# Attention turned back by channel, another order within a mixer period, and early fetches for the second projections

## What was changed

In the mixers the attended values are computed by channel (64 channels of a key head as weights, four heads' probabilities as 512 columns), copied by ScalarE into the score buffer, turned back by four transposes and then scaled. The order of a period changes on TensorE and on VectorE. The score buffer moves behind the arena's weight columns, and the first tile of x for the second projections is fetched into it in the last period. The norm's gains are fetched at the kernel's start; in the projections ScalarE issues its transfers before it works on the first x, and fewer places wait for the constants.

```diff
-            uses += [... ("rwkv", b), ("att", a)] + [("gla1", a)] * 4 + [("ke", a), ("gout", a)]
+            uses += [... ("rwkv", b), ("attT", a)] + [("gla1", a)] * 4 + [("att", a), ("ke", a), ("gout", a)]
...
+                        sp.dma_start(arena[:, HEAD_COLUMNS:HEAD_COLUMNS + D], x1[rows_of(0), :]).then_inc(x_early, 16)
...
                 def attend(n):
                     for j in range(4):
                         pe.wait_ge(S[f"prob{j}_taken"], n + 1)
+                    bank = bank_for("attT", n)
+                    for half in range(0 if n else 1, 2):
+                        for g in range(2):
+                            value = Staged(n - 1 + half).v
+                            last = mm(bank[half_of(g), :], value[:, HEAD * g:HEAD * g + HEAD], pT[:, g::2, half::2, :], start=(half == 0 or n == 0), stop=(half == 1))
+                    last.then_inc(S["attT_done"], 1)
+
+                def turn_attended(n):
+                    pe.wait_ge(S["attT_taken"], n + 1)
                     bank = bank_for("att", n)
-                    for h in range(A_HEADS):
-                        j, e, g = h // 4 + 2 * (h % 4 // 2), h % 2, h // 4
-                        for half in range(0 if n else 1, 2):
-                            value = Staged(n - 1 + half).v
-                            last = mm(bank[:, h * HEAD:(h + 1) * HEAD], pT[:, j, 2 * e + half, :], value[:, HEAD * g:HEAD * g + HEAD], start=(half == 0 or n == 0), stop=(half == 1))
+                    for i in range(4):
+                        last = tr(bank[:, i * P:(i + 1) * P], flat(s[:, 0:2, :])[:, i * P:(i + 1) * P], ident[:, :])
                     last.then_inc(S["att_done"], 1)
...
# TensorE's order in a period
                         start_inverse(a)
-                    if valid(b):
-                        state_products(b, 1)
-                    if valid(a):
                         key_values(a)
                     if valid(o):
                         dense(o, 1)
                     if valid(b):
-                        state_addition(b, 1)
+                        state_products(b, 1)
                     if valid(a):
                         Z(a, 1)
                         scores(a, 1)
+                    if valid(b):
+                        state_addition(b, 1)
+                    if valid(a):
                         XY_products(a, 1)
-                        gla_round(a, 0)
-                        Z(a, 2)
                     if valid(o):
                         dense(o, 2)
                     if valid(a):
+                        Z(a, 2)
+                        gla_round(a, 0)
                         XY_products(a, 2)
...
                         attend(a)
                         Z(a, 5)
-                        gla_round(a, 1)
-                        XY_products(a, 5)
                     if valid(o):
                         dense(o, 4)
                     if valid(a):
+                        gla_round(a, 1)
+                        XY_products(a, 5)
+                        turn_attended(a)
                         turn_ke(a)
-                        update_and_weights(a)
                     if valid(o):
                         dense(o, 5)
                     if valid(a):
+                        update_and_weights(a)
                         gla_out(a)
...
# ScalarE
+                def take_attended(n):
+                    act.wait_ge(S["attT_done"], n + 1)
+                    f(flat(s[:, 0:2, :]), bank_of("attT", n), ACT.Copy).then_inc(S["attT_taken"], 1)
...
                         take_Z(a, 5)
+                        take_attended(a)
                         gla_blocks(a)
...
# VectorE's order in a period
                     if valid(b):
                         next_state(b, 0)
+                    if valid(a):
+                        biased(a, 0)
+                    if valid(b):
                         addition(b, 1)
                     if valid(o - 1):
                         out_sum(o - 1)
-                    if valid(a):
-                        biased(a, 0)
...
-                        attended(a)
                         gla_far(a)
                         join(a, 5)
+                        attended(a)
...
# second projections
-                sp.dma_start(xt[:, :], x1[0:P, :]).then_inc(S["x_loaded"], 16)
...
-                pe.wait_ge(S["early_loaded"], N_WEIGHTS)
...
# ScalarE: g_ch no longer among the loads (fetched at the kernel's start), mb last
-                square_x(0)
-                scale_x(0)
                 wsrc = A["w_in_2"][0].rearrange("(k p) n -> p k n", p=P)
...
                 fetch_weights("zb", C2_ZB, C2_GATES)
-                act.wait_ge(S["early_loaded"], N_WEIGHTS)
+                act.dma_start(early["mb"][:, :], ...).then_inc(S["mb_loaded"], 16)
+                square_x(0)
+                scale_x(0)
                 take_h(0)
...
# VectorE
-                dve.wait_ge(S["early_loaded"], N_WEIGHTS)
...
+                take_h(0)
+                dve.wait_ge(S["early_loaded"], N_WEIGHTS)
                 ch.link(ts(qk_g[:, 8:10, :], qk_g[:, 8:10, :], -1.0, None, ALU.mult))
-                take_h(0)
```

More of the change, by code:

```diff
@@ L456, with mixers @@
 DECAY = float(np.exp(-0.5))
-DENSE_PIECES = 8
-def mixers(nc, A, stage1, x1, arena, arena_loaded, keep, const):
+HEAD_COLUMNS = KD * 1024
+def mixers(nc, A, stage1, x1, arena, arena_loaded, x_early, keep, const):
     ident = const["ident"]
@@ L484, in mixers @@
         kk, kn, pr = (arena[:, 2 * M_END + e * R_W:2 * M_END + (e + 1) * R_W] for e in range(3))
+        s = arena[:, HEAD_COLUMNS:].rearrange("p (h t) -> p h t", h=A_HEADS)
         ys = sb("y", [P, 3, D])
-        s, pT = sb("s", [P, A_HEADS, 2 * P]), sb("pT", [P, 4, 4, P])
+        pT = sb("pT", [P, 4, 4, P])
         am, nm, den = sb("am", [P, A_HEADS]), sb("nm", [P, A_HEADS]), sb("den", [P, A_HEADS])
@@ L530, in mixers @@
             uses += [("score2", a), ("score3", a)] + [("gla0", a)] * 4 + [("cum", p + 2)]
-            uses += [(f"prob{i}", a) for i in range(4)] + [("rwkv", b), ("att", a)] + [("gla1", a)] * 4 + [("ke", a), ("gout", a)]
+            uses += [(f"prob{i}", a) for i in range(4)] + [("rwkv", b), ("attT", a)] + [("gla1", a)] * 4 + [("att", a), ("ke", a), ("gout", a)]
             bank_users += [(name, n) for name, n in uses if valid(n)]
@@ L588, in _ @@
                             sp.wait_ge(S[name], TILES)
+                        sp.dma_start(arena[:, HEAD_COLUMNS:HEAD_COLUMNS + D], x1[rows_of(0), :]).then_inc(x_early, 16)
                         src = A["w_in_2"][0].rearrange("(k p) n -> p k n", p=P)
                         for c in range(0, C2_KI, 512):
-                            sp.dma_start(arena.rearrange("p (k n) -> p k n", k=KD)[:, :, c:c + 512], src[:, :, c:c + 512]).then_inc(arena_loaded, 16)
+                            sp.dma_start(arena[:, 0:HEAD_COLUMNS].rearrange("p (k n) -> p k n", k=KD)[:, :, c:c + 512], src[:, :, c:c + 512]).then_inc(arena_loaded, 16)
                 sp.wait_ge(S["x1_stored"], 16 * TILES)
@@ L1077, in turned_probs @@
                     act.wait_ge(S[f"prob{j}_done"], n + 1)
-                    from_one(act, S["att_done"], n)
+                    from_one(act, S["attT_done"], n)
                     first = 0 if n else 1
                     f(pT[:, j, :, :].rearrange("p (e x) t -> p e x t", x=2)[:, :, first:, :], bank_of(f"prob{j}", n).rearrange("p (e x t) -> p e x t", x=2, t=P)[:, :, first:, :], ACT.Copy).then_inc(S[f"prob{j}_taken"], 1)
+                def take_attended(n):
+                    act.wait_ge(S["attT_done"], n + 1)
+                    f(flat(s[:, 0:2, :]), bank_of("attT", n), ACT.Copy).then_inc(S["attT_taken"], 1)
                 def rwkv_squares(n):
@@ L1255, in biased @@
                         from_one(dve, S["sink_exp"], n)
+                        from_one(dve, S["att_done"], n)
                     first = 0 if n else P
@@ L1293, in turned_probs @@
                     dve.wait_ge(S[f"prob{j}_done"], n + 1)
-                    from_one(dve, S["att_done"], n)
+                    from_one(dve, S["attT_done"], n)
                     first = 0 if n else 1
@@ L1306, in attended @@
                     from_one(dve, S["yt0_done"], n - 2)
-                    tt(heads(ys[:, n % 3, 0:512]), heads(bank_of("att", n)), spread(den[:, :].unsqueeze(2), [P, A_HEADS, HEAD]), ALU.mult).then_inc(S["att_taken"], 1)
+                    by_pair = lambda ap: ap.rearrange("p (g i d) -> p i g d", g=2, d=HEAD)
+                    tt(by_pair(ys[:, n % 3, 0:512]), bank_of("att", n).rearrange("p (i g d) -> p i g d", g=2, d=HEAD),
+                       spread(den[:, :].rearrange("p (g i) -> p i g", g=2).unsqueeze(3), [P, 4, 2, HEAD]), ALU.mult).then_inc(S["att_taken"], 1)
                 def rwkv_centre(n):
@@ L1555, with projections @@
 PLAN = plan()
-EARLY = {"g_ch": [P, KD], "pscale": [P, POOL_GROUPS], "pw": [P, POOL_GROUPS, P], "mb": [P, 16], "qk_g": [P, 10, HEAD],
```

(44 more changed lines are left out.)

## The program it belongs to

```python
s = einsum('bnqhgd,bnkhd->bnhgqk', qb, kb) * D ** -0.5      # band of this block and the one before
s = where(valid, s - slopes * dist, -inf)
p = softmax(concatenate([s, sink], -1), -1)[..., :-1]
o = einsum('bnhgqk,bnkhd->bnqhgd', p, vb)                   # attention of the first block
...
h = rms_norm(x, norm_g[layer]); proj = h @ w_in[layer]      # start of the second block
```

## Baseline

| what | us |
|---|---|
| median of three runs | 4102.6 |
| the profiled execution, its own time | 4097.87 |
| its span | 4096.1 |
| TensorE matmuls busy | 3777.2 (92%) |
| VectorE / ScalarE / GpSimd busy | 1792.8 / 1582.5 / 445.6 |
| `dense` in a row, 16 instructions of 128x512 | 7.13 |
| eight instructions of 128x128 transposes (four transposes) | 1.04 to 1.09 |
| last `dense` product of the mixers begins / ends | 1822.91 / 1830.04 |
| ScalarE's last transfer issue of the start of the projections ends | 1872.94 |
| first product of the second projections begins | 1874.29 |

### Profiler output for the unedited kernel

One profiled execution on the slowest core, in us unless ns is written; L12 is line 12 of the kernel. 1 busy time (PEld: TensorE's weight loads), 2 busy tenths in 40 slices (PEclk: granted clock), 3 DMA queues, 4 the chain that ended last, 5 costly groups with the idle time before them and its releaser, 6 DMA issues. The chain is left out here.

```text
span 4096.1 us, 69868 instructions
## 1 busy us (share of the span) xinstructions
PE 3777.2 (92%) x28696; PEld 2843.1 (69%) x28696; DVE 1792.8 (44%) x4449; ACT 1582.5 (39%) x3575; POOL 445.6 (11%) x695
## 2 busy tenths in 40 slices
PE   6899999995899999977998999999996999999998
PEld 6778888884666666645766777778884656666676
DVE  1111111113666666632366777767665333333322
ACT  0222222222333333311356655777772233333320
POOL 0000000002444444420000000000000000000000
PEclk9999999997999999998999999999998999999999
DMA  7111111113111111123111111412114121111111
GB/s 262 42 47 47 47 47 47 47 43 136 52 67 67 67 67 67 67 86 110 43 44 48 58 54 41 155 60 65 53 66 156 57 73 42 56 46 42 61 62 55
DMA packets 130315, 281.93 MB, mean 69 GB/s; under 512 B 35034, under 2 KB 78700, under 8 KB 122484
## 3 DMA queue, kind: packets, MB, share of 16 engines
q1 hardware_dynamic: 111636, 262.51, 18.1%
q10 hardware_dynamic: 16096, 7.14, 0.7%
q0 software_dynamic: 2304, 8.39, 0.5%
HBM read 181.54 MB, written 96.47 MB: 68 GB/s over the span
## 5 line engine op out<-in xcount | busy, mean ns | idle before, releaser
L2375 ACT ACTIVATE at_pT<-at_bank 128x512 f32<-128x512 f32 (+3 forms) x320 | 154.9, 531 | 614.9 <-PE at_bank L2267 613.6
L284 PEld LDWEIGHTS p_bank<-p_hT,w_in 128*128 128x128 f32 x3328 | 374.1, 192 | 12.1 <-issue 12.1
L284 PE MATMUL p_bank<-p_hT,w_in 128*128 128x128 f32 x3328 | 378.5, 275 | 0.0
L1758 PEld LDWEIGHTS p_bank<-p_hT,w_in_rest 128*128 128x128 f32 x3072 | 348.6, 193 | 31.2 <-issue 17.0
L1758 PE MATMUL p_bank<-p_hT,w_in_rest 128*128 128x128 f32 x3072 | 355.0, 277 | 11.8 <-DVE p_st L2056 11.7
L2393 DVE CUSTOM_DVE_ANT_0 at_s<-at_bank,at_bias 128x512 f32<-128x512 f32 (+3 forms) x320 | 182.7, 608 | 388.3 <-PE at_bank L2254 382.8
L290 PE MATMUL p_bank<-w_in,p_hT 128*128 128x512 f32 (+2 forms) x1024 | 310.5, 461 | 0.0
L1878 ACT ACTIVATE p_r<-p_acc,p_mid 128x384 f32<-128x384 f32 (+13 forms) x224 | 292.6, 1306 | 30.6 <-DVE p_acc L2083 26.4
L1749 PE MATMUL p_bank<-arena,p_hT 128*128 128x512 f32 x512 | 232.8, 608 | 35.8 <-ACT p_hT L1872 27.1
L933 PE MATMUL b_banks<-b_wout,b_yT 128*128 128x512 f32 x512 | 262.0, 644 | 2.8 <-DVE b_r L1342 1.5
L290 PEld LDWEIGHTS p_bank<-w_in,p_hT 128*128 128x128 f32 x1024 | 172.0, 190 | 124.0 <-issue 118.2
(11 more groups left out here) (400 smaller groups left out, 5867.3 us busy)
## 6 DMA issues: line engine op xcount, KB each, us to landing
stage<-p_st SPq DMA_DIRECT2D x16, 1856.0 KB, 6.8
arena<-stage SPq DMA_DIRECT2D x16, 1856.0 KB, 8.0
at_rest<-stage SPq DMA_DIRECT2D x16, 1280.0 KB, 5.8
stage<-p_pr SPq DMA_DIRECT2D x128, 128.0 KB, 1.8
ad_w<-in_ada_w SPq DMA_DIRECT2D x6, 2048.0 KB, 18.9
w_in<-in_w_in SPq DMA_DIRECT2D x8, 1280.0 KB, 9.6
p_xt<-in_x SPq DMA_DIRECT2D x16, 512.0 KB, 7.2
b_x<-in_x SPq DMA_DIRECT2D x16, 512.0 KB, 3.3
```

The lines of the kernel that those rows point to most:

```text
L284: last = mm(out, w_in[:, k, c:c + P], hT[:, k, 1:P + 1], start=(k == 0), stop=(k == KD - 1))
L1758: last = mm(bank[:, m * P:(m + 1) * P], weights(k, c + m * P, c + (m + 1) * P), hTs[:, n % 2, k, :], start=(k == 0), stop=(k == KD - 1))
```

## Timing with the edit

Change in run time: +0.42%.

The changed kernel takes 4118.01 us (median of five runs, 4116.93 to 4123.73) against 4099.88 us for the kernel before, timed beside it: a ratio of 1.0042, 95% interval 1.0027 to 1.0056. It is slower by about 18 us. The two profiled executions differ alike, 4115.4 us of span against 4096.1.

A forecast was written before the change was run, and what follows sets the result against it. TensorE was taken to bound the mixers. Per period 2.2 us of waits plus 0.6 of attention minus 1.4 of bank wait gave 1.4 us, over sixteen periods 22 us, the projections' start 0: 4080 us, range 4045 to 4104.

The forecast's parts named there:

- The step that failed: Mixers: products put behind three TensorE waits win 2.2 of 3.5 us a period; the second Z product waits some 1.3 us.
- the old waits: TensorE's mixer waits per period: 2.15 us for the state, 1.07 for the score banks, 0.27 for the attended values.
- The bank wait: Mixers: turned-back attention waits for the second GLA round's bank, freed by VectorE and ScalarE; some 1.4 us lost a period.
- The attention by channel: Mixers: 32 instructions in 3.79 us become 8 of 512 columns (2.2 us) and a transpose (0.9 us); 0.6 us won a period.
- The start of the projections: Second projections: first x follows ScalarE's 29 us of transfer issues, so its earlier fetch wins 0, give or take 2 us.
- the strongest way to the other side: Halves don't overlap (0.7 us lost a period), bank wait stands, VectorE's chain takes back nearly all 3.5 us: 4125 us; slower 0.15.

## Afterwards

### Why the prediction was wrong

The forecast was 4080 us, 22 us faster; the kernel became 18 us slower. The main cause is one place in the order: TensorE now does the first GLA round behind the second Z product. VectorE cannot read the round's blocks until it is there, the running sums wait 1.8 us a period for the bank that VectorE then frees, and TensorE's clock falls to half behind that wait. With the round put back ahead of the Z product, and nothing else altered, the changed kernel took 4076 us instead of 4118; with that order alone (third output piece, second Z product, first GLA round) in the kernel before, it took 4131 instead of about 4100. By place, 9.5 of the 19.3 us between the two profiles arise in the mixers, 3.3 at the start of the second projections and 6.4 behind it.

- **The step that failed** was that 2.2 of TensorE's 3.5 us of waiting a period would be won by putting other products behind the old waits. The reasoning followed VectorE's chain as far as the second Z product and put 1.3 us of waiting there (1.7 was measured). It did not go one step on: the GLA round stands behind this Z product, VectorE's next work needs the round, and the running sums need the bank that this work frees. That is another 1.8 us. A round of 1.2 us moved behind one wait became a second wait. The three old waits summed to 3.5 us a period and were to become 2.7, with the new wait for a bank counted in; the new ones sum to 5.2. With 1.2 us less work a period that makes the 0.5 us by which the period grew, where 1.4 us less had been forecast.
- **The bank wait** behind the second GLA round was foreseen at 1.4 us, as the price of turning the attention back into that bank, and measured at 1.45, but put down to the wrong part. With the attention head by head and the new order it is there as well; by the two orders the moved fifth output piece makes it, which was not run alone. Putting the transposes behind the next output piece, which covers the wait, gave back only 7 us, since 0.7 us of it a period came up again at the start of the next one.
- **The attention by channel** was sized at 0.6 us a period and won 1.2 on TensorE: eight instructions of 512 columns in 1.94 us and the transposes in 0.6. With the round in its better place it is worth 14 us (4090 without it, 4076 with it). The Trainium skill, TensorEngine Tiling (Array Packing), Key Properties, says that tiles of the array work independently and can load weights and multiply in parallel; the trace agrees, as eight output instructions of 512 columns on the full array take 3.6 us and these eight 1.94.
- **Idle time was priced at its own length.** This made little of the miss, but it hid what the order could win. In the kernel before, TensorE's four output instructions behind the 2.4 us wait for the state take 2.96 us where others take 1.98; in the changed kernel the transposes behind the 1.8 us wait take 1.97 instead of 1.04. The granted clock there is 0.50 of full speed, 1.2 GHz, and 1.00, 2.4 GHz, before and after. Over twelve periods the kernel before has ten such stretches, the changed one twelve, and none is left once the round is moved back and no wait is above 1.5 us. The Trainium skill, TensorE: Matmul & The Clock Gate, What's actually happening, puts it so: "the default state is throttled, and activity releases the throttle"; the trace agrees in that in the changed kernel a half-speed stretch stands behind each of the twelve 1.8 us waits, and full speed comes back while TensorE works on. With the round moved back 1.4 us less waiting made the period 3.0 us shorter. The order thus had the means to win more than was forecast, and lost them at one place.
- **The start of the projections** was forecast at nothing, give or take 2 us. It lost 3.3 us in the changed kernel's profile and 1.3 us with the projections' change alone, because ScalarE issues transfers for some 30 us before it looks at an x that is already there. With x squared and scaled first, together with the transposes moved, that gap was 3.9 us shorter; whether the kernel's time gains by it is not shown.
- **Near by luck.** The forecast named 4125 us as the strongest way to the other side, close to the 4118 that were measured. Of its three conditions two held: the wait for the bank stood, and VectorE's chain took back the whole 3.5 us. The third, halves that do not overlap, did not, so that the nearness is in part luck.

What stays open: from the first product of the second projections to the first product of the last attention, the profiles with the changed projections show 1257.5 to 1263.7 us (six kernels), those with the projections of before 1254.5 and 1256.3. The projections' change alone was not clear of no change in time. Of the 6.4 us that the changed kernel loses behind its first projection product, 5.6 lie in this part, and most of them can be placed: one group of products (weights from `w_in_rest`, 3072 instructions) is busy 360.1 us instead of 355.0, and 357.2 where only the mixers' order was changed; in the six kernels with the changed projections it is 360.1 or more. The other products there take 1.5 us less, and no wait of TensorE differs by more than about 2 us. The group's instructions are not slower as such (median 275 ns in both); more of them fall into half-speed stretches, as in this pair, first the kernel before, then the changed one:

```profile
2158.09 3.84 PE L1758 MATMUL p_bank<-p_hT,w_in_rest 128*128 128x128 f32 x32 [2.20 <-DVE p_st L2056]
```

```profile
2173.04 5.46 PE L1777 MATMUL p_bank<-p_hT,w_in_rest 128*128 128x128 f32 x32 [2.21 <-DVE p_st L2074]
```

The wait ahead of them is the same 2.2 us in both; from 2174 to 2176 us the granted clock of the changed kernel is 0.50, and in the kernel before it is 1.00. Why the clock falls in one and not in the other is not shown.

### What to carry to other kernels

When a product is moved behind a wait, follow it past the wait: list what the other engine starts from it and which buffer that work frees, until the chain meets something that was not moved. A removed wait shows only when the sum of all waits in the stretch falls; compare that sum, not the waits that were aimed at. And where the granted clock is below full in a stretch, the idle time in front of it may cost more than its length, as it did here, so that the waits to look at first are the ones with slow products behind them.

### What the runs showed of the hardware

Two neighbouring column halves of the array overlapped nearly fully: eight instructions with 64-column weights and 512 moving columns took 1.94 us, where eight on the full array take about 3.6. Half-speed stretches followed idle times of 1.8 to 2.4 us in periods that were otherwise full, and each cost about 1.6 us beside the idle time. The length of a wait did not decide it alone. In twelve periods each, the kernel before has ten stretches behind its twelve waits of 2.0 to 2.2 us for the state; the changed kernel has twelve behind its twelve waits of 1.8 us for the running sums and none behind those of 1.6 to 2.0 us for the second Z product; with the order alone in the kernel before, the same 1.8 us waits have three behind them. The three kernels whose waits stayed at 1.5 us or less have none in these periods. The kernel with only the transposes moved has nine stretches, two of them longer than the others. ScalarE's transfer issues took 29 to 31 us in total in every order, but the share of each transfer moved: sixteen strided weight fetches took 20.0 us in the kernel before and 10.4 in the changed one, where two fetches ahead of them took 10.7 instead of 1.0.
